# Attention weights and values in whole fp32 in place of two fp32r parts, in a two-layer encoder

## What was changed

The turned weights are copied out once, as fp32 (`pt`), and the values too (`v`). The subtractions that made the low parts are gone, and `weigh_values` has one fp32 matmul for each block of keys where it had three fp32r ones. The semaphore `att_freed`, which counted both uses of a bank, is split into `scores_taken` (after VectorE's bias step) and `pt_made` (after ScalarE's copy), so a bank of turned weights is released by the copy.

```diff
--- before.py
+++ after.py
@@ -110,7 +110,9 @@
 ATT = attention_turns()
 ATT_BANK = [(6, 4, 5, 0)[k] if k < 4 else (6, 4, 5, 0)[k - 4] if k < 8 else (1, 6, 4, 5, 0)[(k - 8) % 5]
             for k in range(len(ATT))]
-ATT_BEFORE = [max((j for j in range(k) if ATT_BANK[j] == ATT_BANK[k]), default=None) for k in range(len(ATT))]
+TURNS = list(ATT)
+ATT_BEFORE = [next((TURNS[j] for j in range(k - 1, -1, -1) if ATT_BANK[j] == ATT_BANK[k]), None)
+              for k in range(len(ATT))]
 
 
 V_TAPS = 20
@@ -176,16 +178,14 @@
             h_lo = sb("h_lo", [P, NF, SEQ], F32R, region)
         with ExitStack() as region:
             prob = sb("prob", [P, 2, GROUP, 3 * P], F32, region)
-            pt_hi = sb("pt_hi", [P, 2, 3, GROUP, P], F32R, region)
-            pt_lo = sb("pt_lo", [P, 2, 3, GROUP, P], F32R, region)
+            pt = sb("pt", [P, 2, 3, GROUP, P], F32, region)
             y_conv = sb("y_conv", [P, NC, SEQ], F32, region)
             odd_taps = sb("odd_taps", [P, SEQ], F32, region)
             q_hi = sb("q_hi", [P, NC, SEQ], F32R, region)
             q_lo = sb("q_lo", [P, NC, SEQ], F32R, region)
             k_hi = sb("k_hi", [P, SEQ], F32R, region)
             k_lo = sb("k_lo", [P, SEQ], F32R, region)
-            v_hi = sb("v_hi", [P, NB, P], F32R, region)
-            v_lo = sb("v_lo", [P, NB, P], F32R, region)
+            v = sb("v", [P, NB, P], F32, region)
             y_attn = sb("y_attn", [P, NC, SEQ], F32, region)
             glu = sb("glu", [P, NC, SEQ + 2 * CONV_PAD], F32, region)
 
@@ -257,10 +257,8 @@
         taps_merged = sem("taps_merged")
         qk_hi = sem("qk_hi")
         v_turned = sem("v_turned")
-        v_hi_made = sem("v_hi_made")
-        v_split = sem("v_split")
+        v_made = sem("v_made")
         scored = sem("scored")
-        att_freed = sem("att_freed")
         exped = sem("exped")
         sink_ready = sem("sink_ready")
         sink_exped = sem("sink_exped")
@@ -268,7 +266,8 @@
         r_den_made = sem("r_den_made")
         diag_made = sem("diag_made")
         turned = sem("turned")
-        pt_hi_made = sem("pt_hi_made")
+        pt_made = sem("pt_made")
+        scores_taken = sem("scores_taken")
         o_made = sem("o_made")
         o_evicted = sem("o_evicted")
         y_hi_made = sem("y_hi_made")
@@ -604,7 +603,7 @@
                     b, kv = divmod(g, 2)
                     n = keys_of(b)[1] * P
                     unit = probs[g % PROBS][:, c, 0:n]
-                    act.wait_ge(att_freed, l * len(ATT) + ATT["scores", g, c] + 1)
+                    act.wait_ge(scores_taken, l * N_UNITS + g * GROUP + c + 1)
                     nc.scalar.activation(unit, unit, ACT.Exp, bias=neg_max[:, g % PROBS, c:c + 1], scale=-1.0,
                                          accum_out=p_sum[:, g % PROBS, c:c + 1]).then_inc(exped, 1)
 
@@ -633,13 +632,13 @@
                         nc.scalar.activation(to, glu[:, c, V_TAPS + t:V_TAPS + t + SEQ], ACT.Copy,
                                              scale=par[:, at:at + 1]).then_inc(tap_product, 1)
 
-                def turned_high(g, c):
+                def keep_turned(g, c):
                     n = keys_of(g // 2)[1]
                     act.wait_ge(turned, l * N_UNITS + g * GROUP + c + 1)
                     if g >= 2 and c == 0:
                         act.wait_ge(o_made, l * N_GROUPS + g - 1)
                     src = att_bank("turned", g, c)[:, 0:n * P].rearrange("p (k q) -> p k q", q=P)
-                    nc.scalar.activation(pt_hi[:, g % 2, 0:n, c, :], src, ACT.Copy).then_inc(pt_hi_made, 1)
+                    nc.scalar.activation(pt[:, g % 2, 0:n, c, :], src, ACT.Copy).then_inc(pt_made, 1)
 
                 root(l, "mix")
                 done = 0
@@ -669,8 +668,7 @@
                 exp_scores(1, 3)
                 exp_sink(1)
                 act.wait_ge(v_turned, l + 1)
-                nc.scalar.activation(v_hi[:].rearrange("p b d -> p (b d)"), side_bank[:],
-                                     ACT.Copy).then_inc(v_hi_made, 1)
+                nc.scalar.activation(v[:].rearrange("p b d -> p (b d)"), side_bank[:], ACT.Copy).then_inc(v_made, 1)
                 for c in range(3):
                     exp_scores(2, c)
 
@@ -685,7 +683,7 @@
                                          scale=par[:, G_ATTN + c:G_ATTN + c + 1]).then_inc(y_hi_made, 1)
 
                 for u, (g, c) in enumerate(UNITS):
-                    turned_high(g, c)
+                    keep_turned(g, c)
                     late = u + LEAD - 1
                     if late < N_UNITS:
                         exp_scores(*UNITS[late])
@@ -953,11 +951,11 @@
                         out=probs[g % PROBS][:, c, 0:n * P], in0=att_bank("scores", g, c)[:, 0:n * P],
                         in1=dist[:, at:at + n * P], scale=slope(kv, c),
                         scalar=neg_sink[:, kv * GROUP + c:kv * GROUP + c + 1], op0=ALU.add, op1=ALU.min,
-                        accum_out=neg_max[:, g % PROBS, c:c + 1]).then_inc(att_freed, 1)
+                        accum_out=neg_max[:, g % PROBS, c:c + 1]).then_inc(scores_taken, 1)
 
                 def sink_args(g):
                     kv = g % 2
-                    dve.wait_ge(att_freed, l * len(ATT) + ATT["scores", g, GROUP - 1] + 1)
+                    dve.wait_ge(scores_taken, l * N_UNITS + (g + 1) * GROUP)
                     nc.vector.tensor_tensor(sink_arg[:, g % PROBS, :], neg_max[:, g % PROBS, :],
                                             par[:, SINK + kv * GROUP:SINK + (kv + 1) * GROUP],
                                             ALU.add).then_inc(sink_ready, 1)
@@ -969,13 +967,6 @@
                                             ALU.add).then_inc(den_made, 1)
                     dve.wait_ge(den_made, l * N_GROUPS + g + 1)
                     nc.vector.reciprocal(r_den[:, g % PROBS, :], den[:, g % PROBS, :]).then_inc(r_den_made, 1)
-
-                def turned_low(g, c):
-                    n = keys_of(g // 2)[1]
-                    dve.wait_ge(pt_hi_made, l * N_UNITS + g * GROUP + c + 1)
-                    src = att_bank("turned", g, c)[:, 0:n * P].rearrange("p (k q) -> p k q", q=P)
-                    nc.vector.tensor_tensor(pt_lo[:, g % 2, 0:n, c, :], src, pt_hi[:, g % 2, 0:n, c, :].bitcast(F32),
-                                            ALU.subtract).then_inc(att_freed, 1)
 
                 nc.vector.memset(glu[:, :, 0:CONV_PAD], 0.0).then_inc(padded, 1)
                 nc.vector.memset(glu[:, :, CONV_PAD + SEQ:], 0.0).then_inc(padded, 1)
@@ -1018,10 +1009,6 @@
                 bias_scores(1, 3)
                 sink_args(1)
                 bias_scores(2, 0)
-                dve.wait_ge(v_hi_made, l + 1)
-                nc.vector.tensor_tensor(v_lo[:].rearrange("p b d -> p (b d)"), side_bank[:],
-                                        v_hi[:].rearrange("p b d -> p (b d)").bitcast(F32),
-                                        ALU.subtract).then_inc(v_split, 1)
                 for c in range(1, GROUP):
                     bias_scores(2, c)
                 sink_args(2)
@@ -1034,7 +1021,6 @@
                                                    y_conv[:, c, :], ALU.mult, ALU.add).then_inc(centred, 1)
 
                 for u, (g, c) in enumerate(UNITS):
-                    turned_low(g, c)
                     if u + LEAD < N_UNITS:
                         late = int(u < LATE_TAPS)
                         bias_scores(*UNITS[u + LEAD], done, late)
@@ -1245,6 +1231,15 @@
                     pe.wait_ge(evicted, turn_no(l, MIX_T + t) + 1 + BANKS)
 
 
+                def bank_taken(k):
+
+                    if ATT_BEFORE[k] is None:
+                        tile_taken({6: 9, 4: 10, 5: 11, 0: 12, 1: 13}[ATT_BANK[k]])
+                    elif ATT_BEFORE[k][0] == "scores":
+                        pe.wait_ge(scores_taken, l * N_UNITS + UNITS.index(ATT_BEFORE[k][1:]) + 1)
+                    else:
+                        pe.wait_ge(pt_made, l * N_UNITS + UNITS.index(ATT_BEFORE[k][1:]) + 1)
+
                 def scores(g, c):
 
                     b, kv = divmod(g, 2)
@@ -1254,10 +1249,7 @@
                     q, keys = slice(b * P, (b + 1) * P), slice(first * P, (first + n) * P)
                     to = att_bank("scores", g, c)[:, 0:n * P]
                     tile_taken(IN_TILES.index(f"q{c}"))
-                    if ATT_BEFORE[k] is None:
-                        tile_taken({6: 9, 4: 10, 5: 11, 0: 12, 1: 13}[ATT_BANK[k]])
-                    else:
-                        pe.wait_ge(att_freed, l * len(ATT) + ATT_BEFORE[k] + 1)
+                    bank_taken(k)
                     nc.tensor.matmul(to, q_hi[rows, c, q], k_hi[rows, keys], start=True, stop=False)
                     nc.tensor.matmul(to, q_hi[rows, c, q], k_lo[rows, keys], start=False, stop=False)
                     nc.tensor.matmul(to, q_lo[rows, c, q], k_hi[rows, keys], start=False,
@@ -1280,14 +1272,13 @@
 
                     first, n = keys_of(g // 2)
 
```

(11 more changed lines are left out.)

## The computation

```python
def windowed_gqa_sink(q, k, v, sink):
    ...
    scores = jnp.einsum("bnqkgd,bnskd->bnkgqs", q, kb).astype(jnp.float32) * scale
    ...
    m = jnp.maximum(jnp.max(scores, axis=-1, keepdims=True), sink_b)
    p = jnp.exp(scores - m)
    denom = jnp.sum(p, axis=-1, keepdims=True) + jnp.exp(sink_b - m)
    o = jnp.einsum("bnkgqs,bnskd->bnqkgd", (p / denom).astype(v.dtype), vb)
    return o.reshape(B, S, D_ATTN)
```

## The kernel as it stood

| | |
|---|---|
| time, median of 3 runs | 1894.48 us (1881.7 to 1894.71) |
| profiled execution, its own time | 1882.95 us |
| its span, first to last instruction | 1881.1 us |
| busy TensorE | 1834.1 us (97%) |
| busy VectorE | 984.9 us (52%) |
| busy ScalarE | 758.2 us (40%) |
| busy GpSimd | 1137.9 us (60%) |
| granted TensorE clock, mean | 0.985 |

### One profiled run, no edit

The page is one execution under the profiler, slowest core; times in us unless marked ns, Lnnn a source line. Parts: engine busy times, 40 slices in busy tenths (PEclk is TensorE's granted clock), DMA queues, the critical chain, the costliest instruction groups (busy, mean ns, idle before and its releaser), DMA issues.

```text
span 1881.1 us, 25283 instructions
## 1 busy us (share of the span) xinstructions
PE 1834.1 (97%) x8160; PEld 1508.1 (80%) x8160; DVE 984.9 (52%) x1203; ACT 758.2 (40%) x988; POOL 1137.9 (60%) x595
## 2 busy tenths in 40 slices
PE   6999999999999999999999999999999999999996
PEld 5888888878778888888878888887877888888885
DVE  7644443369946554443365445334887554454334
ACT  2433332246766333332333433223577644333221
POOL 4544457769667444467744444676885854444774
PEclk9999999999899999999999999999989999999998
DMA  4322223321012322223332232333211122222331
GB/s 146 117 95 100 90 75 100 106 95 62 24 57 92 109 89 100 91 77 94 119 102 90 100 100 74 92 93 112 77 35 46 68 102 99 100 89 81 93 93 58
DMA packets 53425, 166.68 MB, mean 89 GB/s; under 512 B 6000, under 2 KB 6256, under 8 KB 53360
## 3 DMA queue, kind: packets, MB, share of 16 engines
q1 hardware_dynamic: 52128, 163.78, 27.4%
q10 hardware_dynamic: 1232, 2.10, 0.3%
HBM read 163.76 MB, written 2.10 MB: 88 GB/s over the span
## 4 chain that ended last, share of the span: by engine, by line
PE 88%; DVE 5%; issue 4%; POOL 2%; ACT 0%; DVEq 0%; DMA 0%; POOLq 0%; ACTq 0%
PE bank L1150 29%; PE bank L1151 28%; PE bank L1152 28%; DVE xs_hi L848 1%; DVE bank L930 1%; DVE xs_lo L780 1%; PE bank L1274 1%; POOL x L518 1%; PE bank L1261 0%; DVE prob L952 0%; PE bank L1168 0%; POOL w_lo L397 0%; DVE pt_lo L977 0%; DMA x<-xT 0%; PE bank L1263 0%
## 5 line engine op out<-in xcount | busy, mean ns | idle before, releaser
L397 POOL TENSOR_TENSOR w_lo<-stage,w_hi 128x1024 fp32r<-128x1024 f32 x352 | 893.4, 2539 | 639.4 <-ACT w_hi L538 638.9
L538 ACT ACTIVATE w_hi<-stage 128x1024 fp32r<-128x1024 f32 x352 | 373.0, 1061 | 885.6 <-PE bank L1152 882.0
L1150 PE MATMUL bank<-xs_hi,w_hi 128*128 128x512 f32 x1688 | 663.6, 393 | 18.9 <-POOL w_lo L397 11.4
L1152 PE MATMUL bank<-xs_hi,w_lo 128*128 128x512 f32 x1688 | 659.6, 391 | 0.0
L1151 PE MATMUL bank<-xs_lo,w_hi 128*128 128x512 f32 x1688 | 659.5, 391 | 0.0
L1150 PEld LDWEIGHTS bank<-xs_hi,w_hi 128*128 128x128 f32 x1688 | 318.3, 189 | 89.3 <-issue 13.3
L1152 PEld LDWEIGHTS bank<-xs_hi,w_lo 128*128 128x128 f32 x1688 | 318.2, 189 | 66.5
L1151 PEld LDWEIGHTS bank<-xs_lo,w_hi 128*128 128x128 f32 x1688 | 318.3, 189 | 66.2 <-issue 1.4
L807 DVE TENSOR_TENSOR work<-bank,rstd 128x512 f32<-128x512 f32 x176 | 120.6, 690 | 401.2 <-PE bank L1152 400.3
L1152 PE MATMUL bank<-h_hi,w_lo 128*128 128x512 f32 x704 | 274.2, 390 | 0.0
L1151 PE MATMUL bank<-h_lo,w_hi 128*128 128x512 f32 x704 | 274.2, 389 | 0.0
(11 more groups left out here) (152 smaller groups left out, 1411.1 us busy)
## 6 DMA issues: line engine op xcount, KB each, us to landing
stage<-w_gu SPq DMA_DIRECT2D x176, 512.0 KB, 3.3
stage<-w_down SPq DMA_DIRECT2D x64, 384.0 KB, 3.1
stage<-w_down SPq DMA_DIRECT2D x64, 320.0 KB, 2.9
stage<-w_in SPq DMA_DIRECT2D x24, 512.0 KB, 3.3
stage<-w_out SPq DMA_DIRECT2D x16, 512.0 KB, 3.3
x<-xT ACTq DMA_DIRECT2D x4, 512.0 KB, 6.4
stage<-w_in SPq DMA_DIRECT2D x8, 256.0 KB, 2.6
out<-result SPq DMA_DIRECT2D x8, 256.0 KB, 2.2
```

Of the source, the lines that this page charges most:

```text
L397: nc.gpsimd.tensor_tensor(w_lo[:, r, :], stage[:, r, :], w_hi[:, r, :].bitcast(F32), ALU.subtract).then_inc(split, 1)
L538: nc.scalar.activation(w_hi[:, r, :], stage[:, r, :], ACT.Copy).then_inc(hi_made, 1)
L1150: nc.tensor.matmul(to, wh, mh, start=first, stop=False)
L1152: return nc.tensor.matmul(to, wl, mh, start=False, stop=last)
```

## Measured

About level: a run takes 0.35% less time than it did.

The changed kernel takes 1880.53 us (median of 20 runs, 1876.74 to 1884.16) where the kernel before takes 1884.4 us (median of 20 runs, 1881.55 to 1894.85). The ratio is 0.9965, 95% interval 0.9953 to 0.9978: a third of a per cent faster, and clear of the measurement's uncertainty. The profiled execution of the changed kernel took 1878.36 us.

The account below looks back on a forecast made before the run. TensorE was taken to bound the kernel; fp32 matmuls add 8 to 11 us, lower-clock blocks about 2, and 4 to 7 come back, summed as about 4 us more: 1896 us, range 1882 to 1905.

Parts of the forecast that it names:

- fp32 matmuls that cost 10 to 13 us: Blocks of keys, both layers: 40 whole fp32 matmuls replace fp32r groups, 8 to 11 us more, about 2 for lower-clock blocks.
- 4 to 7 us given back: Attention stage: banks free half a microsecond sooner, no low-part wait (2.6 us), fewer weight-load waits, lighter VectorE start.
- the sum left TensorE's clock as it was: Whole kernel: fp32 price less what comes back, about 4 us more, 0.2%, with no term for a changed clock.
- 2 us for blocks at the lower clock: Few blocks of keys at the lower granted clock (0.73 between 468 and 482 us): about 2 us added.
- the way to the other side: Up to channel mean: VectorE paces, 20 steps fall up to 0.475 us, clock lifts sooner; 12 us lower; no own chance.
- VectorE's other savings are not on the path: VectorE's taps and score steps: paced by scores TensorE delivers, so their savings gain no time; no size given.
- The level: Whole kernel before the change: the starting time the forecast stood on, 1894.48 us, median of three runs.
- TensorE is full in the stage: Between 495 and 510 us: TensorE bounds most of the touched stretch, busy 14.39 of 15 us, VectorE 14.90.
- the wait for the low part: TensorE's waits for VectorE's subtractions that make the low part: 2.6 us in all, counted in what comes back.

## Afterwards

### Why the forecast was wrong

The forecast was 1896 us, about 4 us slower, from fp32 matmuls that cost 10 to 13 us and 4 to 7 us given back. The change is faster, with a ratio of 0.9965 (0.9953 to 0.9978) and medians of 1880.53 against 1884.4 us.

- **Main cause of the outcome: in the changed kernel TensorE's clock falls less often or for less long at the start of the attention stage.** Of 20 runs of the changed kernel, 19 had a mean granted clock of 0.988 or more; of 34 runs of the kernel before, none had more than 0.987. With the subtractions put back into the changed kernel, all 12 runs had 0.984 to 0.986, both layers of the trace have the fall, and the median was 1889.63 us, 9.1 us more than the changed kernel's, part of it the waits for the subtractions themselves. That the falls lie at the stage's start is known from the traced executions alone. In one trace of the changed kernel the clock stayed at 1.00 from the first turning of weights to the mean over the convolution's channels; this stretch, called the stage here, took 43.35 and 43.40 us in the two layers, and the execution 1878.36 us. In another it fell to half in both layers, the stage took 47.40 and 47.42 us, and the execution 1884.27 us. The kernel before, with the falls in both layers, has 47.30 and 47.90 us and 1882.95 us. With falls in both layers the change is therefore worth nothing (1.3 us more in these single executions); its gain is the executions in which they don't come.
- **The step that failed: the sum left TensorE's clock as it was.** It had no term for the fall at the stage's start going away, and even added 2 us for blocks at the lower clock; a clock that rises sooner stood only in the way to the other side, 12 us lower, at 1882 us. It went that way, but by 3.9 us, a third of it. In the trace of before, the fall (a mean clock of 0.57 over 12 us) came just behind 1.65 us of waits, of which the change takes half away. In the changed kernel the stage with and without the falls differs by 4 us in each layer, 8 in all; 2.5 us of that are lost again behind the convolution's variance, where the clock is low in the trace without the falls (5.22 and 5.28 us from the variance's sum to TensorE's next statistic step, the spreading of the factors, against 4.01 and 3.98 in the trace with them). What remains, 5.6 us, is nearly all of the 5.9 us between the two executions.
- **The price of fp32 was put too high, at 10 to 13 us.** It was read from one statistic that starts behind a wait, 0.96 us; blocks of keys in a row take 0.86 to 0.89 us each (three in 2.58 and 2.68 us), where three fp32r matmuls took 0.69 to 0.73, so a block costs about 0.16 us more, not 0.19 to 0.27. All 20 blocks of a layer were charged alike. The 13 that stand ahead of the channel mean cost 2.2 us (the stage takes 47.41 us with fp32 and 45.17 with three fp32r matmuls, both without subtractions and with falls in both layers). The five between the mean and the variance's sum cost 0.37 us in a layer (12.53 against 12.16), as TensorE waits there for GpSimd's sums with either, and with the two behind it the stretch up to the spreading of the factors is 0.4 to 0.6 us longer there. In all, these two executions differ by 6.2 us (1884.27 against 1878.11). With the subtractions in place, one fp32 matmul instead of three fp32r costs 5.8 us between the medians (1889.63 against 1883.83), though the ratio, 1.0011 (0.999 to 1.0031), is not clear of noise. Both are half of what was forecast. The Trainium skill, FP8 and Floating Point Precision, section "TensorE Precision Notes", says that true fp32 goes through the array in four passes; the trace agrees, since one fp32r matmul of this shape is 0.23 us behind the last, and 0.86 us is 3.7 of those.
- **"VectorE's other savings are not on the path" failed.** With as many subtractions on VectorE as before, but with no engine waiting for them, the changed kernel took 1895.09 us, slower than with the subtractions on the path (1889.63 us). In the first layer TensorE then waited 1.6 us for the bias steps (1.36 us of it at the stage's start) and 1.5 us for VectorE's sum of the channels. That run overstates the load, as its subtractions took 52 us in all and not 30.6, but it shows where the load goes. The saving without subtractions and with three fp32r matmuls kept (low parts left out) was 6.1 us between the medians (1877.72 against 1883.83), part of it clock; between the two traced executions, both with falls in both layers, it was 4.8 us (1878.11 against 1882.95).
- **The level was too high, and the terms do not give the number.** The forecast stood on the median of three runs, 1894.48 us; over 20 runs the kernel before has 1884.4. That is 10.1 of the 15.5 us between 1896 and 1880.53, and only by it did the time end below 1882. Two of the three runs fell among the kernel's longest, near 1894 us; the six of 34 other runs that took as long had a mean clock of 0.976 to 0.979. The terms themselves, 10 to 13 less 4 to 7 us, make 3 to 9 with 6 in the middle, and 4 us on 1894.48 would be 1898.
- **What held:** TensorE is full in the stage (15.00 of 15 us between 495 and 510 us); the wait for the low part is gone; the saving without the clock, 4.8 us, lies in the 4 to 7 us given back; with falls in both layers, price and saving nearly cancel.

Why the clock falls in one execution and not in the next stays open. The same matmuls, with waits of 0.41 and 0.43 us, were followed by a fall in one execution, and with 0.37 and 0.45 us not in another; over the 8 us around them TensorE was busy 7.16 us in the one and 7.18 in the other. Filling the three waits of the kernel before with useless matmuls moved the first layer's fall behind the next waits in the traced execution, and gave executions of 1878.64 to 1881.86 us at a clock of 0.991 beside others of 1892.13 to 1893.62 us at 0.982 or 0.983. That subtractions on VectorE bring the falls back is what the runs' clocks show (0.984 to 0.986 with the subtractions put back into the changed kernel, 0.985 to 0.987 with subtractions that no engine waits for, 0.987 to 0.992 without). Their going is not enough by itself: with three fp32r matmuls and no subtractions the runs' clocks were 0.986 to 0.989, and both traced executions had the fall in both layers, so that the fp32 matmuls help to avoid it beside the missing subtractions is not ruled out. Whether the subtractions act by VectorE's busy time, by its waits for ScalarE's copies or by one of TensorE's waits is not shown, and a kernel with no waits at all in the first 20 us of the stage was not tried.

### What to carry to other kernels

Where TensorE's clock falls in a stage that a change touches, price the fall as a term of its own, from the records at either clock, and give the change a chance to bring it or take it away; here it decided the outcome. Take the price of a matmul from start to start in a row of the same kind, not from one behind a wait, and count only the blocks that stand ahead of the next wait for another engine. One trace can show a kernel with or without such a fall: look at the clock of all the runs before reading a stage's time, or the median of three runs, as the kernel's own.

### What the runs showed of the hardware

The granted clock fell to half behind waits of less than 1 us each (0.84, 0.41 and 0.40 us in the kernel before; 0.41 and 0.43 us in one execution of the changed one), though TensorE was busy 6.60 and 7.16 of the 8 us around them, and stayed low for 10 to 14 us in the kernel before, or 17 where the waits had been filled (0.57 over 12 us and 0.50 over 12 us before, 0.53 over 18 with the waits filled). The Trainium skill, TensorE: Matmul & The Clock Gate, section "A second HAM failure mode: psum-queue depth-cycling", describes a kernel whose TensorE idles briefly between groups of matmuls while it cycles through PSUM banks, and whose clock swings between its two levels; the traces here agree, with waits of 0.4 to 0.9 us at banks that go round.

VectorE's subtractions took up to 2655 ns where both operands were in SBUF and up to 558 ns where one was in PSUM, in a stretch where GpSimd was at work too. The Trainium skill, SBUF — State Buffer, section "SBUF: two separate sides", says that VectorE with two operands in SBUF and GpSimd reading there lock each other out for a whole instruction; the longer subtractions agree with it, though no run here took GpSimd away.
